# Grouped norm of a hybrid layer kernel: GpSimd adds the two squared tiles of each group, TensorE sums four tiles instead of eight, one place later in its order

**Trace summary.** How to read it: one execution, slowest core, us unless ns; L and a number is a source line. 1 busy time by engine, 2 the same in 40 slices (tenths; PEclk the granted TensorE clock), 3 DMA queues, 4 the chain that set the end, 5 groups by cost and what they waited for, 6 DMA issues and landing times.

```text
span 1202.2 us, 15182 instructions
## 1 busy us (share of the span) xinstructions
PE 1152.5 (96%) x5898; PEld 946.5 (79%) x5898; DVE 626.9 (52%) x757; ACT 513.4 (43%) x879; POOL 519.7 (43%) x381
## 2 busy tenths in 40 slices
PE   4899999999999999999979999999999999999997
PEld 4788888878888877887867888888788887778876
DVE  5806355668786444445340433565877754132364
ACT  4235257754435433223333534665445453232422
POOL 2335434434334455544415363434343425455541
PEclk9999999999999999999979999999999999999998
DMA  9654513334442445443313462322524423333322
GB/s 304 195 134 150 153 54 91 85 105 131 115 117 77 137 152 167 141 142 104 90 35 97 132 212 71 94 82 82 147 88 105 130 64 88 105 105 88 105 76 83
DMA packets 222200, 139.22 MB, mean 116 GB/s; under 512 B 11912, under 2 KB 212656, under 8 KB 222128
## 3 DMA queue, kind: packets, MB, share of 16 engines
q1 hardware_dynamic: 221480, 137.59, 40.0%
q10 hardware_dynamic: 648, 0.66, 0.2%
HBM read 135.08 MB, written 2.62 MB: 115 GB/s over the span
## 4 chain that ended last, share of the span: by engine, by line
PE 52%; DVE 3%; DMA 2%; ACT 1%; POOL 1%; issue 0%; SPq 0%; DVEq 0%; ACTq 0%
PE main L519 47%; DMA raw<-in_w_in 2%; PE psC L519 2%; DVE h_lo L1451 1%; PE psA L519 1%; PE psB L519 1%; POOL w_lo L481 1%; ACT w_hi L853 0%; DVE xbc L1406 0%; DVE y_lo L1446 0%; SPq L429 0%; PE psB L661 0%; ACT h_hi L853 0%; PE psB L681 0%; DVE misc L1286 0%
## 5 line engine op out<-in xcount | busy, mean ns | idle before, releaser
L481 POOL TENSOR_TENSOR w_lo<-raw,w_hi 128x512 fp32r<-128x512 f32 x352 | 504.2, 1454 | 650.1 <-ACT w_hi L853 650.1
L519 PE MATMUL main<-h_hi,w_hi 128*128 128x512 f32 x1152 | 463.2, 402 | 17.0 <-DVE h_lo L1171 6.3
L519 PE MATMUL main<-h_hi,w_lo 128*128 128x512 f32 x1152 | 452.9, 393 | 0.0
L519 PE MATMUL main<-h_lo,w_hi 128*128 128x512 f32 x1152 | 452.6, 393 | 0.0
L853 ACT ACTIVATE w_hi<-raw 128x512 fp32r<-128x512 f32 x352 | 203.8, 623 | 357.2 <-PE main L519 267.2
L519 PEld LDWEIGHTS main<-h_hi,w_hi 128*128 128x128 f32 x1152 | 218.8, 190 | 76.2 <-issue 22.3
L519 PEld LDWEIGHTS main<-h_hi,w_lo 128*128 128x128 f32 x1152 | 218.8, 190 | 47.1
L519 PEld LDWEIGHTS main<-h_lo,w_hi 128*128 128x128 f32 x1152 | 219.2, 190 | 45.4 <-issue 1.9
L1440 DVE TENSOR_TENSOR tmp<-main,misc 128x512 f32<-128x512 f32 x32 | 22.1, 690 | 178.1 <-PE main L519 172.2
L1286 DVE SCALAR_TENSOR_TENSOR misc<-main,cols,misc 128x511 f32<-128x511 f32 (+2 forms) x96 | 71.9, 749 | 65.6 <-ACT misc L853 63.0
L519 PE MATMUL main<-y_hi,w_hi 128*128 128x512 f32 x256 | 101.6, 397 | 2.6 <-DVE y_lo L1446 2.6
(11 more groups left out here) (226 smaller groups left out, 1083.6 us busy)
## 6 DMA issues: line engine op xcount, KB each, us to landing
raw<-in_w_in SPq DMA_DIRECT2D x128, 512.0 KB, 3.8
xbc<-in_w_ada SPq DMA_DIRECT2D x16, 512.0 KB, 4.8
zs<-in_w_ada SPq DMA_DIRECT2D x16, 512.0 KB, 4.6
raw<-in_w_pc SPq DMA_DIRECT2D x16, 512.0 KB, 3.8
raw<-in_w_out SPq DMA_DIRECT2D x16, 512.0 KB, 3.7
zs<-in_w_ada SPq DMA_DIRECT2D x16, 256.0 KB, 5.6
big<-in_w_ada SPq DMA_DIRECT2D x16, 256.0 KB, 6.1
tmp<-step_rows SPq DMA_DIRECT2D x8, 512.0 KB, 3.9
```

The source lines that it names most:

```text
L481: nc.gpsimd.tensor_tensor(lo_b[:, cut, :], raw_b[:, cut, :], hi_b[:, cut, :].bitcast(F32), ALU.subtract).then_inc(s_split[b], 2 * BT_ // kt)
L519: return nc.tensor.matmul(o, a, b_, start=start, stop=stop)
```

**Old kernel.**

| | before |
|---|---|
| median of 3 runs | 1201.2 us (1198.88 to 1203.27) |
| profiled execution, its own time | 1203.91 us |
| profiled execution, span | 1202.2 us |
| granted TensorE clock, mean | 0.98 |
| TensorE busy | 1152.5 us, 96% |
| TensorE weight loads (overlap the products) | 946.5 us, 79% |
| VectorE busy | 626.9 us, 52% |
| ScalarE busy | 513.4 us, 43% |
| GpSimd busy | 519.7 us, 43% |

**Computes.**

```python
def _rms(x):
    xf = x.astype(jnp.float32)
    return xf * lax.rsqrt(jnp.mean(xf * xf, axis=-1, keepdims=True) + EPS)

# in each of the two layers, h the modulated norm of x:
proj = h @ w_in                      # columns shared out among three mixers and their gates
ya = attention(q, k, v) * silu(ga)
yb = multiscale_pool(u) * silu(gp)
y  = (ssd(xs, dt, a, bm, cm) + d_skip * xs) * silu(z)
yc = _rms(y.reshape(b, s, 4, 256)).reshape(b, s, 1024) * norm_w
merged = g0 * (ya @ w_pa) + g1 * (yb @ w_pb) + g2 * (yc @ w_pc)
x = x + gate * (merged @ w_out)
```

**Modification.** GpSimd, after the weight splits of a pair, waits for the squares and adds the odd feature tile of each group to the even one, in place: one operation of 128 x 512 per pair. `norm_mm` waits for that, and makes one product per group in place of two that accumulate. In TensorE's order it moves from ahead of the pair's last half-depth tile to behind it.

```diff
@@ gpsimd, at the end of each pair p
                         split(l, u + 1 + m, 1, BT_)
+                    pool.wait_ge(s_ysq, l * PAIRS + p + 1)
+                    sq = buf_x.rearrange("p (g t n) -> p g t n", t=2, n=PAIR)
+                    nc.gpsimd.tensor_tensor(sq[:, :, 0], sq[:, :, 0], sq[:, :, 1], ALU.add).then_inc(s_ysum, 1)
@@ tensor
             def norm_mm(l, p):
-                pe.wait_ge(s_ysq, l * PAIRS + p + 1)
+                pe.wait_ge(s_ysum, l * PAIRS + p + 1)
                 for g in range(SG):
-                    for t in range(2):
-                        last = mm(psC1[:, g * P:(g + 1) * P], ones[:, 0:1].broadcast_to([P, P]),
-                                  buf_x[:, (2 * g + t) * P:(2 * g + t + 1) * P], t == 0, t == 1)
+                    last = mm(psC1[:, g * P:(g + 1) * P], ones[:, 0:1].broadcast_to([P, P]),
+                              buf_x[:, 2 * g * P:(2 * g + 1) * P])
                 last.then_inc(s_yn, 1)
@@
                     h_tile(l, u + 2, 0)
+                    tile(l, u + 2, 1, y_hi, y_lo, 0, BT_)
                     norm_mm(l, p)
-                    tile(l, u + 2, 1, y_hi, y_lo, 0, BT_)
```

More of the change, by code:

```diff
@@ L231, in build @@
         s_yo, s_st, s_stu = sem("y_off"), sem("states"), sem("state_updated")
-        s_yd, s_yu, s_yz, s_ysq = sem("y_diag"), sem("y_combined"), sem("y_gated"), sem("y_squared")
+        s_yd, s_yu, s_yz, s_ysq, s_ysum = (sem(n) for n in ("y_diag", "y_combined", "y_gated", "y_squared",
+                                                            "y_squares_paired"))
         s_yn, s_y = sem("y_norm_product"), sem("y_normed")
```

**Forecast.** TensorE was taken as the bound, busy 96% of the span. Of 7.8 us less work, 5.9 us becomes waits and 0.5 us is lost twice: 1201.2 - 1 = 1200.2 us; predicted 1200.0 us, range 1195.0 to 1203.5 us.

**After the run.** Run time went up by 0.85%.

The changed kernel takes 1213.6 us (median of 8 runs, 1211.25 to 1215.49), the kernel before 1202.7 us (8 runs): ratio 1.0085, 95% interval 1.0069 to 1.0102. By the ratio it is slower by 10.2 us, 0.85%, although TensorE has 64 instructions less to do.

What follows compares the result with a forecast made beforehand.

Steps and rivals of the forecast that it cites:

- TensorE comes 0.98 us earlier and waits 0.98 us longer: gain zero: At the three pair ends per layer with a next pair, the 0.98 us saved on TensorE becomes equal waiting.
- GpSimd's addition ... falls into its 6.77 us of idle time ...; it costs nothing: At the pair's end, GpSimd's addition of about 1.45 us fits its idle time, since the squares are done; cost zero.
- Those follow ScalarE's rounding ..., which had waited 3.37 us for the weights' DMA: At a pair's end, GpSimd's low weights, awaited 0.30 us by TensorE's next tile, follow ScalarE's DMA-delayed rounding, not the norm.
- There up to 0.98 us can be kept: At each layer's last pair, no decay rows follow; less a 0.5 us stall, about 0.5 to 1 us is kept twice.
- The later norm delays Ln and Exp: At all eight ends VectorE's chain slips about 0.5 us each, giving 1205 us; slower by over 0.3% had chance 0.10.

**Why the prediction was wrong.**

The forecast was 1200.0 us, between 1195.0 and 1203.5 us, with a time within 0.3% of before as the likeliest outcome. Measured were 1213.6 us against 1202.7 us.

**The main cause of the slowdown is TensorE's clock.** The change makes TensorE wait about 2.0 us at each of the six pair ends that have a next pair, in place of about 0.4 us, and behind five of those waits the granted clock fell to half for over 3 us, at 1.6 us each: 8.0 us. The 1.6 us that each wait grew are 0.90 us of saved products and 0.68 us by which GpSimd's addition delayed VectorE, and neither was enough alone. With the addition taken out the waits were 1.2 to 1.7 us and the clock stayed full (1202.6 us). Making the norm's products twice, which adds 7.2 us of useless work, brought the waits to 1.0 to 1.3 us, kept the clock full and took about 6 us off (1207.5 us). Leaving out work ahead of the same waits, with no addition anywhere, lengthened them from about 1.35 to 2.0 us and added about 6 us (1202.6 to 1208.5 us). The Trainium skill, TensorE: Matmul & The Clock Gate, section "The HAM clock gate", says that a hardware monitor sets the array's clock, 1.2 or 2.4 GHz, by how busy the engine has lately been; the traces agree: over windows of one microsecond the granted clock is 1.00 or 0.50 of full, with other values only where it changes.

**"TensorE comes 0.98 us earlier and waits 0.98 us longer: gain zero."** This step, that work saved ahead of a fixed wait turns into an equal wait and costs nothing, failed twice over. That the saved time turns into waiting was right: without the addition 1.7 us of 7.2 reached the end (ratio 0.9986, 0.997 to 1.0002). But a wait was taken to cost its own length, and here the clock fell behind it and slowed the work that followed. And the wait grew by 1.6 us, not 0.98, for the next reason. The saving itself was slightly oversized: a call went from 1.95 to 1.05 us, not to 0.98, so 0.90 us each and 7.2 us in all, not 7.8.

**"GpSimd's addition ... falls into its 6.77 us of idle time ...; it costs nothing."** This failed. GpSimd was idle, but VectorE was not: its y_lo (the low part of the pooling mixer's output), 0.69 us before, took 1.37 us at every pair end while the addition ran, and at the six ends with a next pair that delayed what TensorE waits for, 6 x 0.68 = 4.1 us. Without the addition y_lo took 0.69 us again. Idle time of an engine says nothing of what its work does to a neighbour. The Trainium skill, SBUF — State Buffer, section "Who interferes with whom", says that VectorE and GpSimd share one pair of ports as an exclusive lock, that a VectorE instruction with two inputs in SBUF contends with a GpSimd instruction that reads SBUF, and that the order of issue decides which of them is blocked. The trace agrees: the addition ran from 279.90 to 281.19 us, y_lo from 280.38 to 281.75 us, and both have two inputs in SBUF.

**"Those follow ScalarE's rounding ..., which had waited 3.37 us for the weights' DMA", so that this chain ends the wait.** The path was wrong: the chain was real but it was not the last to arrive. What came last was VectorE's second scan, which held GpSimd's split back: before and after the change the next tile started 1.2 us behind the scan's end at all six ends. With the scan cut to an eighth the tile came 1.3 to 1.8 us earlier behind y_lo at five ends, the waits there fell to 0.25 to 0.58 us, and the kernel took 1196.6 us; only then did the DMA set the start. The misreading mattered: y_lo stands ahead of the scans, so what lengthened it lengthened the wait. The split's own row, on record before the change, was the sign of it: two operations in 3.36 us, where two that meet nothing take 2.53 us.

**"There up to 0.98 us can be kept", with a new stall of 0.5 us, at the two last pairs.** The first half held but for the size, the stall did not come: TensorE shows no wait behind the last pairs, and 0.90 us was kept twice.

**"The later norm delays Ln and Exp", the way named for a slower kernel.** It was the wrong one: with the order alone changed the time was 1204.0 us, ratio 1.0007. At the ends with a next pair ScalarE, itself held by the weights' DMA, started Ln between 0.4 us earlier and 0.7 us later against y_lo; at layer 0's last pair it was 1.6 us later, and TensorE did not wait for that.

The sum from the profiled execution: 8.0 us for the clock, 4.1 us for y_lo, less 1.8 us kept, 10.3 us; the ratio 1.0085 is 10.2 us. That two such sums meet so closely is partly luck, as the number of falls differs from one execution to the next.

**What to carry to other kernels.**

Before taking work from a matrix engine that already waits at the same point in every round, ask how long the wait becomes: at these pair ends waits of 0.25 to 1.67 us left the clock alone, while behind waits of about 2 us it fell nine times in twelve, and the kernel with less work was the slower one. That is no limit to rely on: elsewhere in the same kernels a wait of about 1.75 us had a fall beside it seven times in fourteen. Before putting work on an idle GpSimd, look at what VectorE does in that very microsecond. And where a row waits for GpSimd, compare the duration of GpSimd's operation with its shortest record: here the excess was a wait for VectorE that no releaser named.

**What the runs showed of the hardware.**

The granted clock took its half level behind waits of TensorE of 1.89 to 2.19 us, five of six in the changed kernel and four of six in the kernel with less work; behind the waits of 1.67 us or less at these pair ends, in five kernels, it never fell. Each fall cost 1.6 us: the tile of 24 products behind it took 7.1 to 7.2 us, against 5.57 us at full clock.

While VectorE's scan (128 x 1024, both inputs in SBUF, 2.27 us) ran, a GpSimd tensor operation whose record had already begun made no progress until the scan's end: at the third pair end after the change it began 2.06 us before that end, and its record of two lasted 4.38 us, with the next tile 1.2 us behind the scan as ever. So GpSimd's busy time counts the wait. The other way round, GpSimd's addition held back VectorE's y_lo by 0.68 us.
